# The last expert unit's rows by one-hot products, and the other rows read back earlier, in a mixture-of-experts layer

## The diff under test

The last unit's rows no longer come back through DRAM. Its entries in the scatter table get 8192 added, which puts them out of bounds, so its scatter writes nothing, and `ybuf` is filled with zeros earlier by eight transfers of 0.5 MB that SyncE issues among the weights of the mixers' second gate. VectorE computes a weighted one-hot matrix of the last unit's slots against tokens in the routing stage (six small instructions there, one multiply of `onep`), and builds `dgw` there rather than at the end. TensorE transposes the one-hot by eight products after the second unit's up products, and ScalarE copies it to `held`.

At the end SyncE reads `ybuf` back when the scatter before the last has landed and the ring's places that `gat` overlays are free: two chunks behind the release of `wa`, two behind the end of the last up products. `gat` is laid out by chunk. TensorE then does for each chunk: both halves of the residual, as products with the identity into PSUM; two products of `held` with the halves of `ysb`; and, as before, the two products of `dgw` with `gat` for the upper half. VectorE takes the lower half's start from PSUM; ScalarE's copies into `Xr` are gone, and the norms alternate with the sums by chunk.

```diff
+LOW = (4, 5, 6, 7)
+GONE = 8192.0
...
-    gat = at("gat", 0, [P, 2, NCH, D])
+    gat = at("gat", 0, [P, NCH, 2, D])
-    dgw = at("dgw", 69760, [P, 2, NCH, P])
...
                 sp.dma_start(CT[:, :], consts).then_inc(const_in, 16)
             if x == ("xbc", 2):
                 sp.dma_start(cs[:, :, :], cossin).then_inc(cs_in, 16)
+            if x[0:2] == ("gate", MIX_ORDER[1]):
+                sp.wait_ge(const_in, 16)
+                rows_of = ybuf.rearrange("(r p) (q n) -> r p q n", p=P, n=2 * P)[x[2]]
+                sp.dma_start(rows_of, CT[:, C_MASK:C_MASK + 2 * P].unsqueeze(1).to_broadcast([P, 4, 2 * P])).then_inc(c_in, 16)
             if x == ("fu", 2):
 
                 job_full(sp, ("kc",))
...
                         chosen(j, k, e)
 
         nh = sp.value_load(nbk[0:1, 0:1], min_val=0, max_val=MAXU)
-        for h, last in enumerate((n, nh)):
-            sp.wait_ge(y_out[h], last * 16 + 16)
-            sp.sem_inc(rows_home, 1)
+        sp.wait_ge(y_out[1], nh * 16 + 16)
+        sp.sem_inc(rows_home, 1)
+        sp.wait_ge(y_out[0], n * 16)
+        sp.sem_inc(rows_home, 1)
+        sp.wait_ge(wa_free, n)
+        sp.sem_inc(rows_home, 1)
         for c in range(NCH):
-            sp.dma_start(gat[:, :, c, :], ybuf.rearrange("(k c p) n -> p k c n", k=2, p=P)[:, :, c, :]
+            if c == 2:
+                sp.wait_ge(h_full[0], n)
+                sp.sem_inc(rows_home, 1)
+            sp.dma_start(gat[:, c, :, :], ybuf.rearrange("(k c p) n -> p k c n", k=2, p=P)[:, :, c, :]
                          ).then_inc(gat_in[c], 16)
 
         for c in range(NCH):
             for q in range(2):
                 sp.wait_ge(out_ready, 2 * c + q + 1)
                 sp.dma_start(out[c * P:c * P + P, q * S:q * S + S], orow[:, c, q * S:q * S + S]).then_inc(out_done, 16)
+        sp.wait_ge(y_out[0], n * 16 + 16)
+        sp.sem_inc(rows_home, 1)
         sp.wait_ge(out_done, 32 * NCH)
 
 
...
         up_and_gate(0, 1, 2, 16, True)
         tokens_in(0, 1)
         tokens_in(1, 1)
-        pe.wait_ge(slot_ready, 1)
+        b = claim(pe, ("held",))
+        pe.wait_ge(held_ready, 1)
+        for c in range(NCH):
+            for k in range(2):
+                ins = mm(bk(b)[:, c * P:c * P + P], onep[:, k * NCH + c, :], ID, c + k == 0, c + k == NCH)
+        ins.then_inc(full[b], 1)
         def unit(i, q):
 
             u, j = i * TRIO + q + 1, (q + 1) % SLOTS
...
 
         rounds(0)
 
+        def residual(b, c, first):
+
+            for k in range(4):
+                mm(bk(b)[:, k * P:k * P + P], H[:, first + k, c * P:c * P + P], ID, k == 0, False)
+
+        pe.wait_ge(xs_ready[0], n + 1)
+        pe.wait_ge(xs_ready[1], nh + 1)
+        residual(LOW[0], 0, 0)
+        residual(0, 0, 4)
+        job_read(pe, ("held",))
+        pe.wait_ge(dgw_ready, 1)
+        pe.wait_ge(y_read[0], n + 1)
+        pe.wait_ge(y_read[1], nh + 1)
         for c in range(NCH):
-            b = 4 + c % 2
-            if c >= 2:
-                pe.wait_ge(xrow_ready, c - 1)
-            for k in range(4):
-                ins = nc.tensor.transpose(bk(b)[:, k * P:k * P + P], H[:, k, c * P:c * P + P], ID)
-            ins.then_inc(xrow_full, 1)
-        mm(bk(NCH - 1), ID, CT[:, C_GE:C_GE + S], True, True)
-        pe.wait_ge(dgw_ready, 1)
-        for c in range(NCH):
-            for k in range(4):
-                mm(bk(c)[:, k * P:k * P + P], H[:, 4 + k, c * P:c * P + P], ID, k == 0, False)
-        for c in range(NCH):
+            if c:
+                residual(LOW[c], c, 0)
+                residual(c, c, 4)
+            mm(bk(LOW[c]), held[0:HALF, c * P:c * P + P], ysb[0][0:HALF, :], False, True).then_inc(low_full, 1)
+            mm(bk(c), held[HALF:P, c * P:c * P + P], ysb[0][HALF:P, :], False, False)
             pe.wait_ge(gat_in[c], 16)
             for k in range(2):
-                ins = mm(bk(c), dgw[:, k, c, :], gat[:, k, c, S:D], False, k == 1)
+                ins = mm(bk(c), dgw[:, k, c, :], gat[:, c, k, S:D], False, k == 1)
             ins.then_inc(fin2_ready, 1)
 
 
...
         n = act.value_load(nbk[0:1, 1:2], min_val=1, max_val=MAXU)
         act_columns(0, 1)
         sigma(0, 2)
+        job_full(act, ("held",))
+        A(held[:, :], bk(plan[("held",)][0]), ACT.Copy).then_inc(*t(empty[plan[("held",)][0]], plan[("held",)][1]))
         with act.Fori(0, MAXU // TRIO) as i:
             with act.If(i * TRIO + 1 < n):
                 for a in range(SLOTS):
...
-        for c in range(NCH):
-            act.wait_ge(xrow_full, c + 1)
-            A(Xr[:, 0:4, c, :], bk(4 + c % 2).rearrange("p (k n) -> p k n", k=4), ACT.Copy).then_inc(xrow_ready, 1)
...
-                n_ = ucat[0:1, 1, 2 * NE - 1:2 * NE]
+                n_ = ucat[:, 1, 2 * NE - 1:2 * NE]
-                link(V_.tensor_scalar(sde[0:1, 3:4], nh_[0:1, :], TRIO / 2, SLOTS / 2, ALU.mult, ALU.add))
-                TT(nbk[0:1, 1:2], sde[0:1, 3:4], n_, ALU.max).then_inc(*t(route_done))
+                link(V_.tensor_scalar(sde[:, 3:4], nh_, TRIO / 2, SLOTS / 2, ALU.mult, ALU.add))
+                TT(nbk[:, 1:2], sde[:, 3:4], n_, ALU.max).then_inc(*t(route_done))
...
                 link(V_.reciprocal(sml[:, 2], sml[:, 2]))
                 for k in range(2):
                     link(TT(wts[:, k, :], wts[:, k, :], sml[:, 2], ALU.mult))
+
+                columns, last = um[:, 3 * NTAB:4 * NTAB], sde[:, 1:2]
+                link(V_.tensor_copy(sde[:, 0:1], nbk[:, 1:2]))
+                link(V_.tensor_scalar(last, sde[:, 0:1], 2.0, -2.0, ALU.mult, ALU.add))
+                link(V_.tensor_scalar(vrow[:, 1], columns, last, GONE, ALU.is_equal, ALU.mult))
+                link(V_.scalar_tensor_tensor(um[:, 0:NTAB], columns, last, vrow[:, 0], ALU.is_equal, ALU.mult))
+                link(V_.tensor_reduce(sde[:, 2:3], um[:, 0:NTAB], AX.X, ALU.add))
+                link(V_.scalar_tensor_tensor(sf, bpf[:, 1], sde[:, 2:3], wts[:, :, :].rearrange("p k c -> p (k c)"), ALU.is_equal, ALU.mult))
             elif k0 == "tab":
                 silu_times(0, 1)
                 v.wait_ge(h_full[0], 1)
                 first_tokens(1)
                 job_full(v, s)
-                link(V_.tensor_scalar(tabd[:, :], bk(b)[:, 0:NTAB], QC[:, Q_DUMP:Q_DUMP + 1], None, ALU.add))
+                V_.scalar_tensor_tensor(tabd[:, :], bk(b)[:, 0:NTAB], QC[:, Q_DUMP:Q_DUMP + 1], vrow[:, 1], ALU.add,
+                                        ALU.add).then_inc(*t(empty[b], plan[s][1]))
+                t.settle()
 
                 V_.tensor_scalar(tabt[:, :], tabd[:, :], 4 * S + 2 * S - 1, None, ALU.bitwise_and).then_inc(*t(slot_ready))
+                TT(onep[:, :, :], onep[:, :, :], hb(slotf[:, :, :].rearrange("p k c -> p (k c)"), BLK), ALU.mult).then_inc(*t(held_ready))
+                for k in range(2):
+                    TT(dgw[:, k, :, :], CT[:, C_ID:C_ID + P].unsqueeze(1).to_broadcast([P, NCH, P]), hb(wts[:, k, :], P),
+                       ALU.mult).then_inc(*t(dgw_ready if k else dve_c))
 
 
         for h in range(2):
...
         def rows_sum(c):
 
             v.wait_ge(gat_in[c], 16)
-            v.wait_ge(xrow_ready, c + 1)
-            f = fin[:, c, 0:S].rearrange("p (k n) -> p k n", k=4)
-            link(V_.scalar_tensor_tensor(f, gat[:, 0, c, 0:S].rearrange("p (k n) -> p k n", k=4), wts[:, 0, c:c + 1],
-                                         Xr[:, 0:4, c, :], ALU.mult, ALU.add))
-            V_.scalar_tensor_tensor(fin[:, c, 0:S], gat[:, 1, c, 0:S], wts[:, 1, c:c + 1], fin[:, c, 0:S], ALU.mult,
+            v.wait_ge(low_full, c + 1)
+            link(V_.scalar_tensor_tensor(fin[:, c, 0:S], gat[:, c, 0, 0:S], wts[:, 0, c:c + 1], bk(LOW[c]), ALU.mult, ALU.add))
+            V_.scalar_tensor_tensor(fin[:, c, 0:S], gat[:, c, 1, 0:S], wts[:, 1, c:c + 1], fin[:, c, 0:S], ALU.mult,
                                     ALU.add).then_inc(fin_ready, 1)
 
         def rows_norm(c):
...
                 ins = V_.scalar_tensor_tensor(orow[:, c, o], bk(c) if q else fin[:, c, o], rs3[:, 2, c:c + 1], gfr[q][:, :], ALU.mult, ALU.mult)
                 ins.then_inc(*t(out_ready))
 
-        for k in range(2):
-            ins = TT(dgw[:, k, :, :], CT[:, C_ID:C_ID + P].unsqueeze(1).to_broadcast([P, NCH, P]), hb(wts[:, k, :], P), ALU.mult)
-            ins.then_inc(*t(dgw_ready if k else dve_c))
-        for c in range(NCH):
+        rows_sum(0)
+        for c in range(1, NCH):
             rows_sum(c)
-            if c == 1:
-                rows_norm(0)
-        for c in range(1, NCH):
-            rows_norm(c)
+            rows_norm(c - 1)
+        rows_norm(NCH - 1)
 
 
     @block.gpsimd
```

More of the change, by code:

```diff
@@ L149, in timeline @@
     t += [("rtk", 6), ("ssq2",), ("rtk", 7), ("rt",)] + [("h2tr", c) for c in range(NCH)] + [("g2",), ("cnt",), ("pick", 0), ("bexp",), ("pick", 1),
-                                                                   ("up0",), ("tab",)]
+                                                                   ("up0",), ("tab",), ("held",)]
```

(11 more changed lines are left out.)

## The program it belongs to

```python
def _expert_ffn(t, idx, wts, w1, w3, w2):        # 32 experts, two per token
    ...                                          # tokens sorted by expert, in blocks
    def expert_block(args):
        xb, e = args
        return (jax.nn.silu(xb @ w1[e]) * (xb @ w3[e])) @ w2[e]
    ...
    y_rows = yb.reshape(-1, d)[dest] * wts.reshape(-1)[order][:, None]
    return jnp.zeros_like(t).at[tok].add(y_rows)
# x = x + gate * moe(...), then out = rmsnorm(x) * final_norm_w
```

## Baseline

| what | value |
|---|---|
| time, median of 3 runs | 1133.73 us (1133.18 to 1134.58) |
| the profiled execution's own time | 1133.61 us |
| its span | 1131.5 us |
| PE, busy | 1075.7 us (95%) |
| DVE, busy | 563.2 us (50%) |
| ACT, busy | 321.4 us (28%) |
| POOL, busy | 177.2 us (16%) |
| DMA issues of weights, `wa`, `wb` and `w2` | 28 each, 2048 KB |
| evictions into `ysb` | 33 |
| mean DMA rate from 900 to 1000 us | 425 GB/s |
| mean DMA rate from 1105 us to the end | 245 GB/s |

### Profiler output for the unedited kernel

The page is one execution under the profiler, slowest core; times in us unless marked ns, Lnnn a source line. Parts: engine busy times, 40 slices in busy tenths (PEclk is TensorE's granted clock), DMA queues, the critical chain, the costliest instruction groups (busy, mean ns, idle before and its releaser), DMA issues.

```text
span 1131.5 us, 16338 instructions
## 1 busy us (share of the span) xinstructions
PE 1075.7 (95%) x5795; PEld 687.5 (61%) x5795; DVE 563.2 (50%) x1007; ACT 321.4 (28%) x563; POOL 177.2 (16%) x255
## 2 busy tenths in 40 slices
PE   6999999999999999999999998999999999978985
PEld 4788888887777777777888876333333333322333
DVE  4777787766776778676644547121111121111214
ACT  4543222226444555433533342000000000000003
POOL 0000020001110324443000100222121121211220
PEclk9999999999999999999999999999999999999999
DMA  9522757540111222332322788999999999999975
GB/s 380 209 94 87 280 171 254 190 168 20 56 57 56 76 87 82 105 119 76 112 91 77 309 344 352 381 425 423 425 425 423 426 425 425 426 426 424 425 320 230
DMA packets 41996, 279.53 MB, mean 247 GB/s; under 512 B 7802, under 2 KB 8186, under 8 KB 30144
## 3 DMA queue, kind: packets, MB, share of 16 engines
q1 hardware_dynamic: 34496, 264.68, 58.4%
q0 software_dynamic: 7424, 13.80, 3.6%
HBM read 273.84 MB, written 13.40 MB: 254 GB/s over the span
## 4 chain that ended last, share of the span: by engine, by line
PE 73%; DMA 13%; DVE 8%; ACT 3%; issue 2%; SPq 0%; DVEq 0%; ACTq 0%; POOL 0%; POOLq 0%
PE psum L714 69%; DMA ering<-in_wb 9%; DMA ering<-in_wa 2%; PE psum L1064 1%; DVE ring_lo L1592 1%; PE psum L730 1%; DMA gat<-expert_rows 1%; DVE sc L1858 1%; DVE amx L1869 1%; PE psum L754 1%; DMA xr<-token_rows,idx 1%; DMA Hx<-in_xT 1%; ACT ring_hi L1278 1%; PE psum L1148 0%; DVE yt L1592 0%
## 5 line engine op out<-in xcount | busy, mean ns | idle before, releaser
L714 PE MATMUL psum<-ering,xs 128*64 128x512 f32 x1056 | 238.8, 603 | 18.6 <-DMA ering<-in_wb 11.6
L714 PE MATMUL psum<-Hhi,ring_hi 128*128 128x512 f32 x472 | 188.0, 398 | 0.2
L714 PE MATMUL psum<-Hlo,ring_hi 128*128 128x512 f32 x472 | 185.3, 393 | 0.2 <-DVE Hlo L1592 0.2
L714 PE MATMUL psum<-Hhi,ring_lo 128*128 128x512 f32 x472 | 183.2, 390 | 0.0
L714 PEld LDWEIGHTS psum<-ering,xs 128*64 128x64 f32 x1056 | 76.2, 138 | 159.5 <-issue 137.8
L1592 DVE TENSOR_TENSOR ring_lo<-ring,ring_hi 128x1024 fp32r<-128x1024 f32 x87 | 107.0, 1230 | 103.5 <-ACT ring_hi L1278 102.2
L1592 DVE TENSOR_TENSOR sg<-sg,psum 128x256 f32<-128x256 f32 x66 | 27.8, 421 | 234.1 <-ACT sg L1278 233.0
L714 PE MATMUL psum<-ering,at 128*64 128x512 f32 x528 | 119.5, 597 | 2.2 <-ACT at L1278 2.0
L1278 ACT ACTIVATE ring_hi<-ring 128x1024 fp32r<-128x1024 f32 x87 | 92.2, 1060 | 70.8 <-DMA ring<-in_stream 47.5
L714 PEld LDWEIGHTS psum<-Hhi,ring_hi 128*128 128x128 f32 x472 | 88.7, 188 | 20.3 <-issue 1.0
L714 PEld LDWEIGHTS psum<-Hhi,ring_lo 128*128 128x128 f32 x472 | 88.5, 188 | 19.8
(11 more groups left out here) (358 smaller groups left out, 1421.0 us busy)
## 6 DMA issues: line engine op xcount, KB each, us to landing
ering<-in_w SPq DMA_DIRECT2D x28, 2048.0 KB, 21.9
ering<-in_wb SPq DMA_DIRECT2D x28, 2048.0 KB, 28.0
ering<-in_wa SPq DMA_DIRECT2D x28, 2048.0 KB, 22.9
ring<-in_stream SPq DMA_DIRECT2D x87, 512.0 KB, 4.3
ada_ring<-in_stream SPq DMA_DIRECT2D x32, 512.0 KB, 3.7
ada<-in_adaw SPq DMA_DIRECT2D x4, 2048.0 KB, 10.7
Am<-decay_rows POOLq DMA_DIRECT2D x8, 512.0 KB, 4.2
gat<-expert_rows SPq DMA_DIRECT2D x4, 1024.0 KB, 8.0
```

The costliest lines, as they stand in the source:

```text
L714: return nc.tensor.matmul(out, lhsT, rhs, start=start, stop=stop)
```

## Timing with the edit

New time over old: 1.0098, so slower.

| | before | after |
|---|---|---|
| time, median | 1133.45 us (4 runs, 1132.94 to 1134.58) | 1145.3 us (4 runs, 1143.52 to 1148.34) |
| ratio after to before | | 1.0098, interval 1.0081 to 1.0115 |
| the profiled execution: time, span | 1133.61 us, 1131.5 us | 1148.34 us, 1146.3 us |

The change costs 11 to 12 us. The profiled execution of after is the slowest of its four runs, some 3 us above the median. Its span is 14.8 us longer than before's; 2.5 us of that stand ahead of everything discussed here, in the routing (the first unit's up products begin at 698.25 us, before at 695.72), where the granted clock differs (0.75 against 1.00 from 685 to 690 us).

What follows compares the result with a forecast made beforehand. TensorE was taken to bound the tail: four chunks, 20 us, then 5.7 us, ending the span near 1132.7 rather than 1131.5 us; with 1 us for transposes, 2 us at most, 1.7 taken: 1135.4 us, range 1131.0 to 1137.6.

Steps and rivals of the forecast that it cites:

- the sum: Whole kernel: later span end, 1132.7 rather than 1131.5 us, plus 1 us for transposes; 2 us slower at most, 1.7 taken.
- the read-back would leave the critical path: Tail: waits of 3.25 us for the last scatter and 11.03 us for the read-back come off the last stretch.
- TensorE's own work would take its place: Tail: TensorE's four chunks take 20 us and end near 1127 us, later than all of the read-back.
- the small instructions in the routing: Routing stage on VectorE: these should hide in VectorE's waits, with no time added.
- 1 us, for the transposes: Ahead of the third unit's work on TensorE: 1.92 us of one-hot transposes, partly hidden, counted as 1 us.
- 1.86 us ahead of TensorE's first work behind the loop: Behind the unit loop: an unexplained delay before TensorE's first work at 1107.01 us, which may shrink.
- The cost of a chunk on TensorE: Tail: 1.92 us for eight products, 1.7 to 2.0 for `gat`, likeliest 1.3 for `held`; about 5.0 us a chunk.
- the stretch behind the last product: End of the span: about 1.5, 1.6 and 2.6 us behind TensorE's last products, 5.7 in all.
- The read-back started about 10 us earlier: Tail: the gather waits for the scatter before the last, starts some 10 us earlier; chunks arrive between about 1105 and 1113 us.
- The other side: TensorE starts at 1105.3, `held` products overlap wholly, early delay absorbed: about 1131.0 us; chance of faster by over 0.2%: 0.20.

## Review

### Why the prediction was wrong

The measured loss of 11 to 12 us (from 1133.45 to 1145.3 us, where 1.7 us were forecast) has two causes of about 5 us each, and neither was in the sum: a late credit, worth 4.9 us when given earlier, and a read-back that overlaps TensorE's way out of the unit loop, worth 5.2 us when held back. The prediction saw right that the read-back would leave the critical path and that TensorE's own work would take its place; it missed two waits and the low clock behind each.

**A credit behind new work on VectorE.** The prediction said that the small instructions in the routing would hide in VectorE's waits, gave no price to the multiply of `onep` and the builds of `dgw`, and counted 1 us, for the transposes, for everything early. That term failed: it looked at what the new instructions compute, not at what stands behind them in VectorE's program. The multiply of `onep` and the two builds of `dgw` take 2.4 us ahead of the first `y_read` credit, and the first unit's down product on TensorE cannot start without it (a semaphore increment that says the output place has been read): TensorE idled 2.98 us instead of 0.47, and the product then took 5.35 us instead of 3.65, at a granted clock of 0.68 on the mean. With the two credits given ahead of that work, and nothing else changed, both losses were gone and the time fell from 1145.3 to 1140.41 us. The early part of the change put into the old kernel alone cost 5.3 us, so the delay passes on to the end: the DMA engines' share from 730 to 800 us fell from 0.99 to 0.94, and from 800 to 1060 us it was 1.01 in both, with no room to catch up.

**The early read-back collides with TensorE's way out of the unit loop.** The prediction noticed 1.86 us ahead of TensorE's first work behind the loop, called them unexplained, and kept them, or let them shrink. That term failed too: they grew to 5.02 us. With the read-back held until the last down product had ended, the gap was 2.13 us, and the time fell to 1140.13 us, although the read-back then started 5 us later against that product. So of the 10 us by which the change moved the transfers ahead, the last 5 gained nothing: TensorE was the bound anyway, and the transfers got in its way. Two instruction packets of 16 KB are seen in every one of the six traces ahead of TensorE's start: before the last down product ends where the DMA engines are free, and 0.6 to 0.9 us after it where the read-back fills them. The first product follows the second packet's start by 3.8 to 4.2 us in all six. That it is these packets which come late is still an inference; no run took them away, and nothing in the trace says which engine they are for. "Runtime: NRT & Kernel Launch" of the Trainium skill, under "Instruction fetch mechanics", says that a taken branch to code that is not already loaded makes the engine fetch it by DMA before it goes on, and that instructions are refilled in blocks of 16 KiB. The packets' size agrees (in the trace before, 53 packets carry 0.87 MB), and the way out of the unrolled loop here is a branch; that its target was not loaded no run shows.

**The clock.** The prediction priced all of TensorE's products at the higher level. After the idle 5.02 us the granted clock was 0.50, the 1.2 GHz level, and the first chunk's products took 8.05 us rather than 5.06 (3.77, 2.08 and 2.20 against 1.95, 1.13 and 1.98): 3.0 us more. That was one execution: with the credits given first, behind a gap of 4.89 us, the first chunk lost 1.7 us.

**What was right.** The cost of a chunk on TensorE was put at 5.0 us and came to 4.76; the stretch behind the last product was put at 5.7 us (with 1.6 us for VectorE's last pair itself; between the two ends that it names stand 2.57) and came to 5.9 (1140.39 to 1146.3), though by another path: the chain of waits left TensorE 1.9 us earlier, with the lower half's `held` product, so that this agreement is in part luck. The read-back started about 10 us earlier, as forecast: 4.9 us ahead of the end of the last down product instead of 5.2 us behind it. The transposes were put at 1 us; with both waits taken away (the credits given first and the read-back held back) the whole stretch of the units was 0.6 us longer than before. That kernel took 1136.34 us, 1.9 us above the kernel before (0.5 to 2.8 by its interval), and the prediction had arrived at 1.7. So the sum came close to the change without its two new waits; but in the profiled execution of that kernel 1.7 us went to the lower clock in the first chunk, which the sum did not have, so the agreement is not exact.

**The other side** named in the prediction, 1131.0 us if TensorE left the loop almost without a gap and the early delay were absorbed, did not come near: the gap was no shorter than 1.86 us in any of the six traces, and the early delay was not absorbed.

What stays open: why the granted clock in the routing differs between runs (the first up products start between 694.8 and 698.3 us in the six profiled executions, and take 7.09 us in four of them and 8.78 in two), and whether the tail can gain at all while TensorE makes both halves of the residual there.

### What to carry to other kernels

When work is put into an engine's program, look at which semaphore increments stand behind it and who waits for them: a plain increment by a sequencer has no row in the profile, and its waiter shows as idle for "issue". A transfer that is off the critical path is not free to start early: check what else needs the DMA engines then, and where an engine leaves a loop with a long jump, try the transfer behind it. Price a new wait of TensorE of the size seen here, 3 to 5 us, twice: once for the idle time and once for the products that run at the lower clock behind it, 1.4 to 3.0 us here.

### What the runs showed of the hardware

- An idle time of 2.98 us in place of 0.47 cost TensorE 4.2 us in all, and one of 5.02 us cost 6.2 us more than one of 1.86 us, since the granted clock behind them was 0.68 and 0.50; behind one of 4.89 us it was 0.54, and came back one group of products sooner; behind gaps of about 2 us it stayed up in one execution (2.05 us for 16 records) and fell in another (3.03 us).
- Two products that use 64 rows of the array each, with 512 columns and the two different halves of the rows, were followed by the next work after 1.06 us, where two products of all 128 rows took some 1.8 us. This suggests that part of them ran side by side; no run put them one at a time.
- Eight transfers of 0.5 MB of zeros in the mixers' stage raised the DMA rate there from 52 to 66 GB/s (250 to 400 us) and from 119 to 162 GB/s (400 to 430 us), and left TensorE's busy time as it was, 146.6 and 30.0 us.
